# First block of a two-part network: the projections take rows that are not yet normalised, with the root's factor put in at the copy out, and the first loads are requested in pieces

**Trace summary.** The page is one execution under the profiler, slowest core; times in us unless marked ns, Lnnn a source line. Parts: engine busy times, 40 slices in busy tenths (PEclk is TensorE's granted clock), DMA queues, the critical chain, the costliest instruction groups (busy, mean ns, idle before and its releaser), DMA issues.

```text
span 1924.8 us, 31636 instructions
## 1 busy us (share of the span) xinstructions
PE 1879.2 (98%) x12720; PEld 1726.5 (90%) x12720; DVE 1354.0 (70%) x2154; ACT 958.4 (50%) x1429; POOL 110.6 (6%) x112
## 2 busy tenths in 40 slices
PE   8999999999999999999999999999999999999998
PEld 6888999888899999999888989998999898989997
DVE  5566878745777787677877877777776777875445
ACT  5556444645654445434754454345343565454433
POOL 0000000000000000000001401100110001400100
PEclk9989999997999999999999999999999999999999
DMA  7215777541367777776431157875786442035552
GB/s 286 70 63 197 262 270 292 183 155 66 110 244 284 280 262 278 281 267 221 158 127 67 62 212 279 307 276 213 278 302 226 150 138 103 1 132 198 196 202 82
DMA packets 54510, 374.45 MB, mean 195 GB/s; under 512 B 6016, under 2 KB 6656, under 8 KB 12800
## 3 DMA queue, kind: packets, MB, share of 16 engines
q1 hardware_dynamic: 51808, 362.34, 51.3%
q0 software_dynamic: 2304, 9.93, 1.5%
q10 hardware_dynamic: 288, 0.65, 0.1%
HBM read 371.84 MB, written 1.05 MB: 194 GB/s over the span
## 4 chain that ended last, share of the span: by engine, by line
PE 87%; DVE 7%; ACT 4%; issue 1%; DMA 0%; SPq 0%; DVEq 0%; ACTq 0%
PE bank L707 14%; PE bank L709 14%; PE bank L708 14%; PE bank L870 6%; PE bank L871 6%; PE bank L872 6%; PE bank L783 3%; PE bank L784 3%; PE bank L785 3%; PE bank L1348 2%; DVE w_lo L1988 2%; PE bank L1358 1%; PE bank L1056 1%; PE bank L833 1%; PE bank L1025 1%
## 5 line engine op out<-in xcount | busy, mean ns | idle before, releaser
L1988 DVE TENSOR_TENSOR w_lo<-raw,w_hi 128x2048 fp32r<-128x2048 f32 (+4 forms) x279 | 607.8, 2182 | 76.4 <-ACT w_hi L1446 76.0
L707 PE MATMUL bank<-hT_hi,w_hi 128*128 128x256 f32 x2304 | 654.1, 284 | 2.0 <-DVE scratch L2747 2.0
L708 PE MATMUL bank<-hT_lo,w_hi 128*128 128x256 f32 x2304 | 651.8, 283 | 0.0
L709 PE MATMUL bank<-hT_hi,w_lo 128*128 128x256 f32 x2304 | 651.8, 283 | 0.0
L1446 ACT ACTIVATE w_hi<-raw 128x2048 fp32r<-128x2048 f32 (+4 forms) x268 | 502.1, 1875 | 147.5 <-PE bank L872 116.2
L707 PEld LDWEIGHTS bank<-hT_hi,w_hi 128*128 128x128 f32 x2304 | 440.1, 191 | 8.9 <-issue 6.5
L708 PEld LDWEIGHTS bank<-hT_lo,w_hi 128*128 128x128 f32 x2304 | 440.2, 191 | 2.8 <-issue 0.5
L709 PEld LDWEIGHTS bank<-hT_hi,w_lo 128*128 128x128 f32 x2304 | 440.2, 191 | 0.2
L870 PE MATMUL bank<-w_hi,hid_hi 128*128 128x512 f32 x528 | 206.7, 392 | 1.1 <-DVE hid_lo L2064 0.8
L871 PE MATMUL bank<-w_lo,hid_hi 128*128 128x512 f32 x528 | 206.2, 391 | 0.0
L872 PE MATMUL bank<-w_hi,hid_lo 128*128 128x512 f32 x528 | 205.4, 389 | 0.0
(11 more groups left out here) (410 smaller groups left out, 2451.2 us busy)
## 6 DMA issues: line engine op xcount, KB each, us to landing
raw<-in_wb SPq DMA_DIRECT2D x158, 1024.0 KB, 4.9
raw<-in_wa SPq DMA_DIRECT2D x94, 1024.0 KB, 4.9
scratch<-in_wm SPq DMA_DIRECT2D x72, 1024.0 KB, 7.0
raw<-in_wb SPq DMA_DIRECT2D x8, 940.0 KB, 4.7
raw<-in_wb SPq DMA_DIRECT2D x4, 936.0 KB, 4.7
lnw<-in_ln_g POOLq DMA_DIRECT2D x6, 512.0 KB, 5.0
lnw<-in_ln_b POOLq DMA_DIRECT2D x6, 512.0 KB, 6.1
scratch<-in_c SPq DMA_DIRECT2D x5, 512.0 KB, 3.7
```

Source lines behind the costliest of these rows:

```text
L707: nc.tensor.matmul(out, ah, bh, start=(i == 0), stop=False)
L708: nc.tensor.matmul(out, ah, bl, start=False, stop=False)
L709: last = nc.tensor.matmul(out, al, bh, start=False, stop=(i == n - 1))
L1988: return nc.vector.tensor_tensor(w_lo[:, slot, cols], raw[:, raw_slot, cols], w_hi[:, slot, cols].bitcast(F32), ALU.subtract)
```

**Timings so far.**

| quantity | value |
| --- | --- |
| time, median of 3 runs | 1905.39 us (1905.17 to 1916.05) |
| span of the profiled execution | 1924.8 us |
| TensorE busy | 1879.2 us, 98% of the span |
| VectorE busy | 1354.0 us, 70% |
| ScalarE busy | 958.4 us, 50% |
| chain that ended last, by engine | TensorE 87%, VectorE 7%, ScalarE 4%, issue 1% |
| mean granted TensorE clock | 0.986 of full speed |

**Computes.**

```python
def rmsnorm(x, g):
    y = x * lax.rsqrt(jnp.mean(x * x, axis=-1, keepdims=True) + NORM_EPS)
    return y * g

for l in range(DEPTH):                  # DEPTH = 2, x is 256 x 1024
    h = rmsnorm(x, norm1_g[l])
    p = h @ w_in[l]                     # D_IN columns: queries, keys, values, gates
    x = x + mixers(p) @ w_out[l]        # three kinds of attention
    x = x + ffn(rmsnorm(x, norm2_g[l])) # up, depthwise convolution, gate, down
x = rmsnorm(x, final_g)                 # and then the second network
```

**Patch.** The transposes now take `x` itself, and the features are split without the root's factor. The factor `st[:, 20 + i]` is applied as a scale when ScalarE copies the projection out of its bank. The squares and roots of both row tiles stand after the splits of the features, before the split of the third weight chunk, in both layers. At the start the identity is requested first, then the first row tile, the gain, and half of the first weight chunk; the rest follows, and the first chunk is split in four pieces, each of which frees its part of the products. At the turn from layer 0 to layer 1 the transposes of the first row tile stand two products earlier in the last sweep, the filling transposes there are left out, and the table load that stood ahead of the roots remains only after the last layer. The last chunk of the projection is copied out by two instructions in place of one, since each row tile has its own scale. Some semaphores are merged.

```diff
 # SyncE
-            sp.dma_start(x[:, :, :], t["x"].rearrange("o (t p) d -> p (o t) d", p=P)).then_inc(x_in, 16)
+            rows_of_x = t["x"].rearrange("o (t p) d -> p (o t) d", p=P)
             sp.dma_start(cst[:, 0:P], t["const"][:, 0:P]).then_inc(x_in, 16)
+            sp.dma_start(x[:, 0, :], rows_of_x[:, 0, :]).then_inc(x_in, 16)
+            sp.dma_start(spa[:, 0:KT], t["sa"][0, :, 0:KT]).then_inc(small_in, 16)
+            sp.dma_start(raw[:, 0, 0:2 * HW], t["wa"][0, 0, :, 0:2 * HW]).then_inc(open_in, 16)
...
+                    if (l, n) == (0, 0):
+                        sp.dma_start(raw[:, 0, 2 * HW:CW], t["wa"][0, 0, :, 2 * HW:CW]).then_inc(raw_in[0], 16)
+                        sp.dma_start(x[:, 1, :], rows_of_x[:, 1, :]).then_inc(row_in, 16)
+                        continue
...
 # TensorE
                 if l == 0:
-                    idle_turns(0, 18)
-                    pe.wait_ge(A["xn"], due(A, "xn", 1))
-                    turn_tile(A, xn, 0, 1)
+                    turn_tile(A, x, 0, 1)
+                    idle_turns(0, 10)
...
-                            if (i, half, f) == (1, 1, FT - 1) and turn_first is not None:
+                            if (i, half, f) == (1, 1, FT - 3) and turn_first is not None:
                                 turn_first()
...
 # ScalarE
+            def hi_open(q):
+                cols = slice(q * HW, (q + 1) * HW)
+                act.wait_ge(open_in if q < 2 else raw_in[0], 16)
+                nc.scalar.activation(w_hi[:, 0, cols], raw[:, 0, cols], ACT.Copy).then_inc(open_hi if q < KH - 1 else hi_done, 1)
...
                 if l == 0:
-                    hi_a(0)
-                    rms_tile(NEXT, 1, 3, lambda i, half: None)
                     act.wait_ge(small_in, 16)
+                    hi_tile(A, 0, 0, "g1", range(0, 2))
+                    hi_open(0)
+                    hi_open(1)
+                    hi_tile(A, 0, 0, "g1", range(2, KH))
+                    hi_open(2)
+                    hi_open(3)
+                else:
                     hi_tile(A, 0, 0, "g1", range(KH))
-                    hi_a(1)
-                    hi_tile(A, 0, 1, "g1", range(KH))
-                else:
-                    act.wait_ge(A["x"], summed(l - 1, 1, 0))
-                    square(NEXT, 1, 0)
-                    half_mean(NEXT, 1, 6 * l + 4)
-                    hi_tile(A, 0, 0, "g1", range(0, 2))
-                    act.wait_ge(A["x"], summed(l - 1, 1, 1))
-                    square(NEXT, 1, 1)
-                    root_mean(NEXT, 1, 6 * l + 6)
-                    hi_tile(A, 0, 0, "g1", range(2, KH))
-                    hi_a(1)
-                    hi_tile(A, 0, 1, "g1", range(KH))
+                hi_tile(A, 0, 1, "g1", range(KH))
+                hi_a(1)
                 for i in range(TT):
                     hi_tile(A, 0, i, "g1", range(KH, KT))
+                for i in range(TT):
+                    rms_tile(NEXT, i, 6 * l + 3 * i, lambda i, half: act.wait_ge(A["x"], summed(l - 1, i, half)) if l else None)
...
-                    nc.scalar.activation(pj[:, i, WIN_A_AT[c]:WIN_A_AT[c] + WIN_A[c]], G[i][:, 0:WIN_A[c]], ACT.Copy).then_inc(A["pj"], 1)
+                    act.wait_ge(A["rstd"], due(A, "rstd", i + 1))
+                    nc.scalar.activation(pj[:, i, WIN_A_AT[c]:WIN_A_AT[c] + WIN_A[c]], G[i][:, 0:WIN_A[c]], ACT.Copy,
+                                         scale=row_scale(i)).then_inc(A["pj"], 1)
...
 # VectorE
-            def plain_row(i, n_std, n_rstd):
-
-                normed(NEXT, n_std, A, n_rstd, i)
-                nc.vector.tensor_scalar(xn[:, i, :], x[:, i, :], st[:, 20 + i:21 + i], None, ALU.mult).then_inc(A["xn"], 1)
+            def row_factor(i, n_std):
+
+                dve.wait_ge(NEXT["std"], n_std)
+                nc.vector.reciprocal(st[:, 20 + i:21 + i], st[:, 18 + i:19 + i]).then_inc(A["rstd"], 1)
...
+                lo_tile(A, 0, 1, "g1", range(KH))
+                lo_a(1)
                 for i in range(TT):
                     lo_tile(A, 0, i, "g1", range(KH, KT))
+                for i in range(TT):
+                    row_factor(i, TT * l + i + 1)
                 for c in range(2, A_WIN - 1):
                     lo_a(c)
```

More of the change, by code:

```diff
@@ L161 @@
 PER_A = {
-    "zero": 6, "tp": 12, "blk": 11, "ix": 8, "s": 21, "pt": 21, "o": 21, "ckv": 1, "cs": 1, "cpt": 1, "co": 1,
-    "tp_hi": 32, "pj": 11, "blk_ev": 11, "dup": 4, "ix_relu": 8, "gate_e": 1, "e": 21, "pt_ev": 21, "cg_e": 1,
-    "dila_e": 1, "cexp": 1, "cpt_ev": 2, "ss": 6, "std": 2, "rstd": 4, "xn": 5, "tp_lo": 32, "rope_i": 1, "rope_h": 1,
+    "zero": 6, "tp": 12, "blk": 11, "ix": 8, "s": 21, "pt": 21, "o": 21, "by_pe": 4,
+    "tp_hi": 32, "pj": 11, "blk_ev": 11, "dup": 4, "ix_relu": 8, "by_act": 6, "e": 21, "pt_ev": 21,
+    "ss": 6, "std": 2, "rstd": 4, "xn": 3, "tp_lo": 32, "rope_i": 1, "rope_h": 1,
     "rw": 2, "gate": 1, "ix_acc": 8, "nm": 21, "o_ev": 8, "cg": 1, "cgel": 1, "ckv_ev": 1, "dila": 1, "cnm": 1,
@@ L415, in build @@
         c_in, c_silu = sem("c_in"), sem("c_silu")
-        x_in = sem("x_in")
+        x_in, row_in, rest_in = sem("x_in"), sem("row_in"), sem("rest_in")
+        open_in, open_hi, open_lo = sem("open_in"), sem("open_hi"), sem("open_lo")
         start_in, small_in, out_st = sem("start_in"), sem("small_in"), sem("out_st")
@@ L425, in build @@
             "ss", "std", "rstd", "xn", "tp", "tp_hi", "tp_lo", "pj", "blk", "blk_ev", "rope_i", "rope_h", "dup",
-            "ix", "ix_relu", "ix_acc", "gate", "gate_e", "rw", "cg", "cg_e", "cgel", "ckv", "ckv_ev", "cs", "cnm",
-            "cexp", "cp", "cpt", "cpt_ev", "co", "zero", "s", "nm", "e", "pt", "pt_ev", "o", "o_ev",
-            "dila", "dila_e", "dve", "x", "c1", "cv1", "cv2")}
+            "ix", "ix_relu", "ix_acc", "gate", "by_act", "rw", "cg", "cgel", "by_pe", "ckv_ev", "cnm",
+            "cp", "zero", "s", "nm", "e", "pt", "pt_ev", "o", "o_ev",
+            "dila", "dve", "x", "c1", "cv1", "cv2")}
         B = {n: sem("b_" + n) for n in (
@@ L469, in build @@
         LAG_T, LAG_O, LAG_V = 2, 3, 4
+        SIDE = {"gate_e": 1, "cg_e": 2, "dila_e": 3, "cexp": 4, "cpt_ev": 6, "ckv": 1, "cs": 2, "cpt": 3, "co": 4}
         HIDDEN_AT, GELU_AT, GELU_E_AT, GELU2_AT, CKV_AT, CKV_EV_AT = 1, 6, 7, 8, 10, 11
@@ L635, in _ @@
                     nc.gpsimd.memset(v, 0.0).then_inc(A["zero"], 1)
-                pool.wait_ge(A["xn"], due(A, "xn", 2 * TT + 1))
+                pool.wait_ge(A["xn"], due(A, "xn", TT + 1))
                 pool.dma_start(lnw[:, 0, :], t["gain"][l + 1, :].partition_broadcast(P)).then_inc(gain_in, 16)
                 if l + 1 < DEPTH:
-                    pool.wait_ge(A["xn"], due(A, "xn", 3 * TT + 1))
+                    pool.wait_ge(A["x"], summed(l, 1, 1))
             for l in range(DEPTH):
@@ L774, in token_chunk, with token_part @@
                 return last
-            def token_part(bank, i, slot, half, width, features=None, ks=range(KH)):
+            def token_part(bank, i, slot, half, width, features=None, ks=range(KH), weights=lambda k: None):
                 rows = slice(i * P, (i + 1) * P)
@@ L780, in token_part @@
                     k, cols = half * KH + kk, slice(kk * width, (kk + 1) * width)
+                    weights(k)
                     if features:
@@ L786, in token_part, with token_half @@
                 return last
-            def token_half(banks, slot, half, free, features=None, width=HW, between=lambda: None, amid=None):
+            def token_half(banks, slot, half, free, features=None, width=HW, between=lambda: None, amid=None, weights=lambda k: None):
                 for i in range(TT):
@@ L793, in token_half @@
                     if i == 0 and amid is not None:
-                        token_part(banks[i], i, slot, half, width, features, range(2))
+                        token_part(banks[i], i, slot, half, width, features, range(2), weights)
                         amid()
-                        last = token_part(banks[i], i, slot, half, width, features, range(2, KH))
+                        last = token_part(banks[i], i, slot, half, width, features, range(2, KH), weights)
                     else:
@@ L925, in _, with opening_weights @@
                 if l == 0:
-                    idle_turns(0, 18)
-                    pe.wait_ge(A["xn"], due(A, "xn", 1))
-                    turn_tile(A, xn, 0, 1)
+                    turn_tile(A, x, 0, 1)
+                    idle_turns(0, 10)
                 def turn_next():
-                    pe.wait_ge(A["xn"], due(A, "xn", 2 * TT + 2))
-                    turn_tile(A, xn, 0, 1)
+                    pe.wait_ge(A["x"], summed(l, 0, 1))
+                    turn_tile(A, x, 0, 1)
                 def turn_second():
[L937 to L941, removed]
-                else:
-                    idle_turns(0, 8)
+                    if l == 0:
+                        pe.wait_ge(row_in, 16)
+                    else:
```

(134 more changed lines are left out.)

6 lines of the change are left out of this document (3 added, 3 removed).

**Forecast.** TensorE was taken to bound the projections once the third weight chunk has begun, so its start in each layer sets the end. Summed: -0.6 + 5 us and a few tenths for the split copy out, 1909.5 us, range 1899 to 1916 us.

**Outcome.** Run time went up by 0.63%.

The changed kernel took 1915.49 us (median of 19 runs, 1914.12 to 1927.64), the kernel before 1905.24 us (median of 19 runs, 1905.03 to 1926.69): 10.2 us slower by the medians. The ratio on record is 1.0063, with a 95% interval from 1.0043 to 1.0082.

What follows compares the result with a forecast made beforehand.

Steps and rivals of the forecast that it cites:

- what the roots cost at the third chunk: Both layers: both row tiles' squares and roots, about 5 us, stretch second chunk's rest to third chunk's products from 8.9 to 13.9 us.
- no head start at the turn of the layers: Turn to layer 1: second chunk's rest still begins near 374 us, so the third chunk starts about 5 us later, near 388 us.
- the start: Layer 0: second chunk's rest begins near 13.7 us instead of 19.36 us; third chunk's products at 27.6 us, gaining 0.6 us.
- the forecast's own sum: Layer 0: second chunk's arrival near 12.2 us and ScalarE's 1.9 us were said to put its rest near 13.7 us.
- TensorE's wait: Layer 0, ahead of the third chunk: TensorE waits some 6 us.
- first two terms: Third chunk's start in the two layers: -0.6 us in layer 0 and +5 us in layer 1.
- The few tenths allowed for the copies out: Last chunk of the projection: a few tenths of a us added for the split copy out.
- The rival that was named: ScalarE's squares cost less wait; 5 us earlier first products reach the third chunk, 2 us gained at the turn: about 1898 us.

**Why the prediction was right on the delay and too small.**

**The cause.** The squares and roots of the first normalisation, 4.86 us of ScalarE for both row tiles, now stand between the features' splits and the split of the third weight chunk. TensorE waits 5.4 us in each layer, where it waited under 0.5 us, and its products then begin at the lower level of the clock. With layer 1's roots put back in their old place alone the kernel took 1908.79 us, with the roots left out in both layers 1901.42 us, against 1915.49 us of the changed kernel and 1905.24 us of the kernel before.

**Right: what the roots cost at the third chunk.** The forecast was that from VectorE's rest of the second chunk to the third chunk's products it would take 13.9 us instead of 8.9 us. It took 13.80 us in both layers (15.31 to 29.11 and 365.43 to 379.23 us), of which the roots are 4.86 us, forecast at about 5 us.

**Right: no head start at the turn of the layers.** The forecast was that the third chunk would start about 5 us later there; measured from the end of the last sweep it was 4.49 us later.

**Off by 1.5 us: the start.** VectorE's rest of the second chunk was forecast near 13.7 us, which made a gain of 0.6 us in layer 0; it began at 15.31 us, and the third chunk came 0.89 us later than before. Of these 1.6 us 0.4 us is the forecast's own sum: the arrival near 12.2 us and ScalarE's 1.9 us make 14.1 us. The chunk did land near 12.1 us (requested at 3.56 us, 8.5 us to landing), but ScalarE began to split it only at 13.37 us, behind the features of the second row tile. The chain that leads there goes through a term that the sum lacked, ScalarE's first table load: before, it ran at 0.75 us while ScalarE still waited for the rows; now it stands behind the wait for the first transposes, at 6.47 us, and its 1.28 us lie on the chain. That it explains the other 1.2 us is read from the chain; no run takes the load away. The Trainium skill, "ScalarE: Activation LUTs", section "What ACT_TABLE_LOAD costs", gives about 1.28 us for the load, which the trace shows, and another 1.38 us of drain, which it does not: the split behind this load began at 7.76 us, 0.01 us after its end, and the root behind the load at 21.42 us began at 22.72 us, 0.02 us after.

**The step that failed: TensorE's wait was counted as a delay only.** The forecast said that TensorE would wait some 6 us ahead of the third chunk in layer 0 (measured: 5.40 us), and gave what the clock does after such a wait no place in the sum. The granted clock over the 4 us from 379 us, behind the wait at the turn, was 0.50, the level of 1.2 GHz; in layer 0 it was 0.58 over the 4 us from 29 us, within which it rose again. Products that are 0.23 us apart at the full clock were 0.43 us apart. From the third chunk's start to the next copy out it took 1.55 and 2.21 us longer, 3.8 us together. With the wait filled by 40 transposes of the identity the clock stayed at 1.00, the third chunk started no earlier, and the kernel took 1910.58 us, 4.9 us less. The Trainium skill, "TensorE: Matmul & The Clock Gate", section "HAM oscillation — how this bites in real kernels", describes a product loop whose waits throttle the clock, so that the next tile starts at the half rate; the traces agree, with 0.43 us for 0.23 us between products.

**The sum.** Forecast: -0.6 + 5 us and a few tenths, 1909.5 us, which is 4.1 us above the kernel before (1905.39 us then), 0.3 us less than its own first two terms give. Measured by stretches: 0.89 + 1.55 + 4.49 + 2.21 = 9.14 us. Of the 5.0 us between them the clock is 3.8 us and the start 1.5 us; the turn, 0.5 us less than forecast, and the 0.3 us make up the rest. The time lies inside the range (1899 to 1916 us), near its upper end, but the change costs more than twice what was forecast. The few tenths allowed for the copies out are not seen: without the factor in them the two comparable runs took 1914.79 and 1914.95 us, against 1914.12 us for the lowest run of the changed kernel.

**The rival that was named** was that the earlier first products would reach the third chunk and 2 us would be gained at the turn, at about 1898 us. With the roots left out the first part comes true by 3.5 us: the third chunk then starts at 24.69 us, against 28.22 us before. At the turn 0.34 us is gained even then, and the time is 1901.42 us.

**What stays open.** About 1.1 us stand between the sum by stretches and the difference of the medians. The trace places 0.88 us of them near the end of layer 1's last sweep, where VectorE waits for a load and TensorE then waits 1.06 us for 0.18 us before; that the change is the cause is not shown, since with the wait ahead of the third chunk filled it was 0.18 us and with layer 1's roots put back 0.71 us. And the price of the lower clock differs between executions: behind the same wait in layer 0 it was 1.55 us in the changed kernel's trace and 2.39 us in the one with layer 1's roots put back.

**What to carry to other kernels.**

Taking work off the head of a chain gains only if its new place in the engine's order is not ahead of something that another engine needs next: here 4.86 us of squares and roots moved from waiting time to a place in front of a weight split, and they ate a head start of 3.5 us at the opening and had next to none to eat at the turn. Where a change makes TensorE stand still for microseconds, add to the wait what its next products lose at the lower clock, here 1.55 to 2.39 us behind a wait of 5.4 us. And see what stands ahead of a table load: here ScalarE's first load cost nothing at 0.75 us, in idle time, and lay on the chain at 6.47 us.

**What the runs showed of the hardware that was not expected.**

- Waits of the same length had the clock fall at different points: in layer 0 the 5 us of the wait still read 0.99 granted (24 to 29 us) and the 4 us behind it 0.58, at the turn the wait itself read 0.81 (374 to 379 us) and the 4 us behind it 0.50. The same wait of 5.4 us cost 1.55 us in the one place and 2.21 us in the other.
- 40 transposes of 128x128 in 4.53 us held the granted clock at 1.00, although they filled only the first part of the wait and TensorE then stood still for another 1.04 us.
- A scale read from memory made a copy of 128x512 out of a bank 0.69 us long instead of 0.60 us.
